# Expert units of a routed layer in the order first prompt tile, sample, second prompt tile

## What was changed

The units run as tile 0, tile 2, tile 1, eight heads each, with no alternation. The sums of tile 2 now share PSUM banks 0 to 3 with tile 0, and tile 1 has banks 4 to 7. The sums of tile 2 are added to X in the first step of tile 1, with the former activations of tile 2 as the buffer for one of the two copies across the halves; those of tile 1 are added after the last step. The transposed activations hold the columns of tile 0, tile 2 and tile 1 in that order in the first part of a layer (the sample's 64 columns in the middle), so the next layer's first projection takes tiles 0 and 2 (192 columns) early and tile 1 (128 columns) late, and each copy out of PSUM that had two pieces has three.

```diff
-ORDER = [(0, h) for h in range(PH)] + [(1, 0), (1, 1)]\
-    + [x for h in range(PH - 2) for x in ((2, h), (1, h + 2))] + [(2, PH - 2), (2, PH - 1)]
+SEQ_T = (0, 2, 1)
+PLACE = (0, 2, 1)
+ORDER = [(t, h) for t in SEQ_T for h in range(PH)]
...
-ACC = (0, 0, 4)
+ACC = (0, 4, 0)
+COLS = (slice(0, P), slice(P + DEC_SEQ, TOK), slice(P, P + DEC_SEQ))
+COLS2 = (slice(0, P), slice(2 * P, TOKD), slice(P, 2 * P))
...
-            norm_turn(0, 0, range(2))
-            first_ff(0, slice(0, SEQ))
-            norm_turn(0, 0, [2])
+            norm_turn(0, 0, [0, 2])
+            first_ff(0, slice(0, P + DEC_SEQ))
+            norm_turn(0, 0, [1])
...
                 pe.drain().then_inc(layer_done.sem, 1)
                 if l + 1 < DEPTH:
-                    first_ff(l + 1, slice(0, SEQ))
-                    norm_turn(l + 1, 0, [2])
+                    first_ff(l + 1, slice(0, P + DEC_SEQ))
+                    norm_turn(l + 1, 0, [1])
...
-                            act.activation(buf[:, c, h0:h0 + SEQ], src[:, 0:SEQ], ACT.Copy)
-                            act.activation(buf[:, c, s0:s0 + DEC_SEQ], src[:, SEQ:TOK], ACT.Copy)
+                            for t, to in enumerate((h0, h0 + P, s0)):
+                                act.activation(buf[:, c, to:to + COLS[t].stop - COLS[t].start], src[:, COLS[t]], ACT.Copy)
...
-                    if s + 1 == BEGIN_T[1]:
+                    if s + 1 == BEGIN_T[2]:
                         shift(0)
-                    if s == BEGIN_T[1] + 1:
+                    if s == BEGIN_T[2] + 1:
                         act.wait_ge(*x_done.at(l, 1))
                         squares([0])
-                    if s * GROUP == DONE_T[1]:
-                        shift(1)
-                    if s * GROUP == DONE_T[1] + 2 * GROUP:
+                    if s + 1 == BEGIN_T[1]:
+                        swap()
+                    if s == BEGIN_T[1] + 1:
                         act.wait_ge(*x_done.at(l, 2))
-                        squares([1])
+                        squares([2])
                 act.drain().then_inc(layer_done.sem, 1)
...
-                swap()
+                shift(1)
...
-                    if p == PICKS - 2:
-
-                        normed(l + 1, 0, 1)
...
+                    if s == BEGIN_T[2] + 3:
+                        normed(l + 1, 0, 0)
                     if s == BEGIN_T[1] + 3:
-                        normed(l + 1, 0, 0)
-                    if s == BEGIN_T[1]:
+                        normed(l + 1, 0, 2)
+                    if s == BEGIN_T[2]:
                         add_experts(l, 0)
                         dve.drain().then_inc(x_done.sem, 1)
+                        clear(2)
+                    if s == BEGIN_T[1] - 1:
+                        dve.wait_ge(*sc_ev.at(l, Q_BLOCKS))
                         clear(1)
-                    if s == BEGIN_T[2] - 1:
-                        dve.wait_ge(*sc_ev.at(l, Q_BLOCKS))
-                        clear(2)
-                    if s * GROUP == DONE_T[1] + GROUP:
-                        add_experts(l, 1)
+                    if s == BEGIN_T[1]:
+                        add_experts(l, 2)
                         dve.drain().then_inc(x_done.sem, 1)
...
-                add_experts(l, 2)
+                add_experts(l, 1)
                 fence()
-                dve.tensor_tensor_reduce(HN[2], X[:, 2, :], X[:, 2, :], 1.0, 0.0, ALU.mult, ALU.add, ss[:, 2:3])
+                dve.tensor_tensor_reduce(HN[1], X[:, 1, :], X[:, 1, :], 1.0, 0.0, ALU.mult, ALU.add, ss[:, 1:2])
                 dve.drain().then_inc(ss_ready.sem, 1)
-                normed(l + 1, 0, 2)
+                normed(l + 1, 0, 1)
```

More of the change, by code:

```diff
@@ L193, in build @@
         SHIFT = cut(D_MODEL)
-        SHIFT2 = cut(D_MODEL, at=0)
         W = sb("W", [P, SLOTS, KC, UNIT])
@@ L234, in build @@
         POOL_PARTS = ((POOL_HIST, SEQ, 0), (XQ_S + POOL_HIST, DEC_SEQ, SEQ))
+        POOL_COLS = ((POOL_HIST, COLS[0]), (POOL_HIST + P, COLS[1]), (XQ_S + POOL_HIST, COLS[2]))
         MT = cut(KC, 2 * P, at=0)
@@ L414, in build, with nth @@
         stored = landing("stored", 0)
+        def nth(n, t):
+            return n * TILES + (t if n else PLACE[t])
         def turn(h, t):
@@ L599, in _ @@
                     .then_inc(gain_in.sem, 16)
[L600 to L604, removed]
+            for t in SEQ_T:
+                sp.wait_ge(*hn_ready.at(DEPTH, nth(0, t) + 1))
+                if t < 2:
+                    sp.dma_start(y_prompt[0, t * P:(t + 1) * P, :], HN[t]).then_inc(stored.sem, 16)
+                else:
+                    sp.dma_start(y_sample[0], HN[2][0:DEC_SEQ, :]).then_inc(stored.sem, 16)
             sp.wait_ge(stored.sem, 3 * 16)
@@ L723, in norm_turn @@
                 for t in tiles:
-                    pe.wait_ge(*hn_ready.at(l, n * TILES + t + 1))
+                    pe.wait_ge(*hn_ready.at(l, nth(n, t) + 1))
                     for a in range(TURNS):
-                        done = (n * TILES + t) * TURNS + a
+                        done = nth(n, t) * TURNS + a
                         if done >= 2:
@@ L747, in qkv @@
                     if t < 2:
-                        i = pe.matmul(bank(n % 2, 0, 3 * HW), HT[:, c, t * P:(t + 1) * P], WQKV[par][:, c, :],
+                        i = pe.matmul(bank(n % 2, 0, 3 * HW), HT[:, c, COLS[t]], WQKV[par][:, c, :],
                                       start=c == 0, stop=c == KC - 1)
@@ L754, in qkv @@
                             i = pe.matmul(bank(n % 2, 0, 3 * HW)[k * CHUNK:(k + 1) * CHUNK],
-                                          HT[:, c, SEQ:SEQ + DEC_SEQ], WQKV[k][:, c, :],
+                                          HT[:, c, COLS[2]], WQKV[k][:, c, :],
                                           start=c == 0, stop=c == KC - 1, skip_group_check=True)
@@ L842, in rest_output @@
                     for c in range(KC):
-                        i = pe.matmul(two(bank(4 + u % 3, t * UNIT, (t + 1) * UNIT)), MT[:, c, t * P:(t + 1) * P],
+                        i = pe.matmul(two(bank(4 + u % 3, t * UNIT, (t + 1) * UNIT)), MT[:, c, (1 - t) * P:(2 - t) * P],
                                       W2[u % 2][:, :, c, :], start=c == 0, stop=c == KC - 1)
@@ L888, in rest_scores @@
                         i = pe.matmul(bank(5 + 2 * (h % 2), (2 * k + t) * P, (2 * k + t + 1) * P),
-                                      QS[:, k, t * P:(t + 1) * P], SKT[:, k, :], start=True, stop=True)
+                                      QS[:, k, (1 - t) * P:(2 - t) * P], SKT[:, k, :], start=True, stop=True)
                 i.then_inc(sc_ps.sem, 1)
@@ L1005, in first_ff @@
                         i.then_inc((ff_ps, w_used[FF_SLOT[0]])[k].sem, 1)
-            norm_turn(0, 0, range(2))
-            first_ff(0, slice(0, SEQ))
-            norm_turn(0, 0, [2])
+            norm_turn(0, 0, [0, 2])
+            first_ff(0, slice(0, P + DEC_SEQ))
+            norm_turn(0, 0, [1])
             for l in range(DEPTH):
                 pe.wait_ge(*nt_ev.at(l, TILES * TURNS))
-                first_ff(l, slice(SEQ, TOK))
+                first_ff(l, slice(P + DEC_SEQ, TOK))
                 def ff(u):
@@ L1053, in _ @@
                         pe.wait_ge(*pl_ev.at(l, c - 1))
-                    for a, n, at in POOL_PARTS:
-                        i = pe.matmul(bank(4 + c % 2, at, at + n), POOLW[:, c, :], SUMS[c][:, a:a + n],
+                    for a, to in POOL_COLS:
+                        i = pe.matmul(bank(4 + c % 2)[:, to], POOLW[:, c, :], SUMS[c][:, a:a + to.stop - to.start],
                                       start=True, stop=True)
@@ L1075, in _ @@
                         n = P if t < 2 else DEC_SEQ
-                        i = pe.transpose(bank(6 + hh % 2, t * P, t * P + n), OALL[0:n, t, hh, :], ident[0:n, 0:n])
+                        i = pe.transpose(bank(6 + hh % 2)[:, COLS[t]], OALL[0:n, t, hh, :], ident[0:n, 0:n])
                     i.then_inc(yt_ps.sem, 1)
@@ L1118, in _ @@
                         if s == BEGIN_T[t]:
-                            pe.wait_ge(*acc_clear.at(l, t + 1))
+                            pe.wait_ge(*acc_clear.at(l, PLACE[t] + 1))
                     if s + AHEAD < CHUNKS:
@@ L1143, in _ @@
                         pe.wait_ge(*x_done.at(l, 2))
-                        norm_turn(l + 1, 0, [0, 1])
+                        norm_turn(l + 1, 0, [0, 2])
                 pe.drain().then_inc(layer_done.sem, 1)
                 if l + 1 < DEPTH:
-                    first_ff(l + 1, slice(0, SEQ))
-                    norm_turn(l + 1, 0, [2])
+                    first_ff(l + 1, slice(0, P + DEC_SEQ))
+                    norm_turn(l + 1, 0, [1])
                 pe.wait_ge(*layer_done.at(l, 4))
@@ L1168, in turned @@
                 for t in tiles:
+                    to = (COLS2 if n else COLS)[t]
                     for a in range(TURNS):
[L1170 to L1173, removed]
+                        act.wait_ge(*nt_ps.at(l, nth(n, t) * TURNS + a + 1))
```

(48 more changed lines are left out.)

## The computation

```python
def peer(h, wq, subkeys, u, v):
    B, T, D = h.shape
    n = B * T
    hf = h.reshape(n, D)
    q = (hf @ wq).reshape(n, PEER_HEADS, 2, D_KEY // 2)      # 8 heads
    s = jnp.einsum('nhpd,pkd->nhpk', q, subkeys).astype(F32)  # 2 x 128 keys
    top_s, top_i = lax.top_k(s, PEER_TOPK)                    # 16
    cand = (top_s[:, :, 0, :, None] + top_s[:, :, 1, None, :]).reshape(n, PEER_HEADS, PEER_TOPK * PEER_TOPK)
    best_s, best_c = lax.top_k(cand, PEER_TOPK)
    ...
    idx = i1 * N_KEYS + i2
    gate = jax.nn.softmax(best_s, axis=-1).astype(h.dtype)
    ...
        act = jax.nn.gelu(jnp.einsum('nd,nhkd->nhk', xb, u[ib]), approximate=False)
        return jnp.einsum('nhk,nhkd->nd', gb * act, v[ib])

def layer(x, ...):
    ...
    x = x + m @ w_out
    x = x + peer(rmsnorm(x, norm2_g), peer_wq, peer_subkeys, peer_u, peer_v)
```

## Where the time went without the edit

| | |
|---|---|
| time, median of 3 runs | 2521.17 us |
| span of the profiled execution (its own time) | 2515.4 us |
| PE busy | 1900.7 us (76%) |
| DVE busy | 1588.1 us (63%) |
| POOL busy | 778.0 us (31%) |
| ACT busy | 677.1 us (27%) |
| DMA | 852.11 MB, mean 339 GB/s |
| indirect gathers (software queue) | 677.24 MB |

### Its profile

The page is one execution under the profiler, slowest core; times in us unless marked ns, Lnnn a source line. Parts: engine busy times, 40 slices in busy tenths (PEclk is TensorE's granted clock), DMA queues, the critical chain, the costliest instruction groups (busy, mean ns, idle before and its releaser), DMA issues.

```text
span 2515.4 us, 31102 instructions
## 1 busy us (share of the span) xinstructions
PE 1900.7 (76%) x10724; PEld 1080.3 (43%) x10724; DVE 1588.1 (63%) x4316; ACT 677.1 (27%) x1675; POOL 778.0 (31%) x831
## 2 busy tenths in 40 slices
PE   7999988888787655555599999899777875555554
PEld 6556876654343211111165568866443441111111
DVE  3644156556767787888636531665666678788886
ACT  2423033332213222222333221333322222222223
POOL 0122022333433344444202110232344434444441
PEclk9999999998888778777799999999899988777777
DMA  6135849999999999999742357699999999999996
GB/s 217 66 119 178 317 191 417 417 412 419 419 420 404 415 416 415 413 416 418 317 155 73 131 191 285 254 417 417 409 419 420 419 410 412 420 415 412 413 411 263
DMA packets 156764, 852.11 MB, mean 339 GB/s; under 512 B 19312, under 2 KB 39280, under 8 KB 72640
## 3 DMA queue, kind: packets, MB, share of 16 engines
q0 software_dynamic: 95280, 677.24, 65.2%
q1 hardware_dynamic: 61328, 172.89, 18.8%
HBM read 843.35 MB, written 6.71 MB: 338 GB/s over the span
## 4 chain that ended last, share of the span: by engine, by line
DMA 33%; PE 25%; DVE 12%; issue 8%; PEld 7%; PEldq 6%; POOL 5%; ACT 3%; DVEq 2%; ACTq 0%; SPq 0%; POOLq 0%
DMA MIX_RINGS<-in_peer_uv_dram,IDX 15%; DMA W<-in_peer_uv_dram,IDX 10%; DMA WQKV_E<-in_peer_uv_dram,IDX 7%; PE ps L748 7%; PEldq L992 5%; PEld ps L816 4%; PE ps L1022 3%; POOL MIX_RINGS L697 3%; PE ps L766 3%; DVE MIX_RINGS L1595 2%; DVEq L1436 2%; PE ps L754 2%; DVE W L1595 1%; POOL W L697 1%; PE ps L776 1%
## 5 line engine op out<-in xcount | busy, mean ns | idle before, releaser
L990 PE MATMUL ps<-MIX_RINGS,GC 64*64 64x512 f32 x3200 | 664.4, 756 | 229.8 <-ACT GC L1219 218.3
L697 POOL DMA_INDIRECT MIX_RINGS<-in_peer_uv_dram,IDX x400 | 430.9, 1077 | 768.2 <-PEq L992 450.4
L990 PE MATMUL ps<-W,GC 64*64 64x512 f32 x1456 | 406.6, 751 | 267.3 <-ACT GC L1219 262.1
L990 PEld LDWEIGHTS ps<-MIX_RINGS,GC 64*64 64x64 f32 x3200 | 158.7, 162 | 535.7 <-issue 284.5
L697 POOL DMA_INDIRECT W<-in_peer_uv_dram,IDX x182 | 200.2, 1100 | 410.9 <-PEq L992 361.7
L1595 DVE CUSTOM_DVE_ANT_0 MIX_RINGS<-MIX_RINGS 128x1024 f32<-128x1024 f32 x224 | 269.0, 1223 | 81.7 <-DMA MIX_RINGS<-in_peer_uv_dram,IDX 75.8
L1595 DVE CUSTOM_DVE_ANT_0 MIX_RINGS<-MIX_RINGS,WQKV_E 128x1024 f32<-128x1024 f32 x176 | 213.2, 1225 | 161.1 <-DMA MIX_RINGS<-in_peer_uv_dram,IDX 155.1
L1219 ACT ACTIVATE GC<-twins,WV 128x64 f32<-128x64 f32 x640 | 170.3, 336 | 533.8 <-DVEq L1608 533.8
L990 PEld LDWEIGHTS ps<-W,GC 64*64 64x64 f32 x1456 | 95.8, 163 | 485.8 <-ACT GC L1219 284.0
L1213 ACT ACTIVATE GV<-AV 128x4 f32<-128x4 f32 x160 | 32.9, 205 | 749.4 <-DVEq L1596 749.3
L1595 DVE CUSTOM_DVE_ANT_0 W<-W,MIX_RINGS 128x1024 f32<-128x1024 f32 x126 | 154.0, 1225 | 40.1 <-DMA W<-in_peer_uv_dram,IDX 31.8
(11 more groups left out here) (276 smaller groups left out, 2789.6 us busy)
## 6 DMA issues: line engine op xcount, KB each, us to landing
W<-in_merge_w_dram SPq DMA_DIRECT2D x40, 1024.0 KB, 5.0
W<-in_merge_w_dram SPq DMA_DIRECT2D x60, 512.0 KB, 14.5
WQKV_E<-in_qkv_w_dram SPq DMA_DIRECT2D x16, 1536.0 KB, 7.4
W<-in_query_w_dram SPq DMA_DIRECT2D x16, 1024.0 KB, 11.7
W<-in_w_in_dram SPq DMA_DIRECT2D x12, 1024.0 KB, 11.6
W<-in_query_w_dram SPq DMA_DIRECT2D x20, 512.0 KB
W<-in_out_w_dram SPq DMA_DIRECT2D x8, 1024.0 KB, 13.7
MIX_RINGS<-in_peer_uv_dram,IDX POOLq DMA_INDIRECT x400, 14.8
```

What stands on the lines that cost most here:

```text
L697: pool.indirect_dma_start(UV[r], None, table, bass.IndirectOffsetOnAxis(IDX[:, n % 2, j:j + 1], 0))\
L990: pe.matmul(ps[o:o + CHUNK, n:n + 512], w[r, :], v[r, d * 512:(d + 1) * 512], start=False, stop=False, skip_group_check=True)
```

## On the chip

The kernel now needs 0.7% more time.

The kernel takes 2538.66 us (median of 4 runs, 2537.16 to 2539.89), 17.2 us more than the kernel before beside it (2521.41 us). The ratio is 1.007, 95% interval [1.0058, 1.0081]: slower, by 0.70%. The profiled execution has a span of 2538.0 us, near the median; that of before (2515.4 us) lies 6 us under its median, so the two traces differ by 22.6 us, more than the medians do.

The account below looks back on a forecast made before the run. The prediction took the DMA to bound the expert part, with the DVE becoming the limit in the sample units. Per layer, 8 us lost less some 2 us saved gave +6 us, +12 us for two: 2533 us, range 2513 to 2556.

Parts of the forecast that it names:

- DVE against DMA per unit: Eight sample units in a row: 22.2 us of DVE against 20.4 us of DMA each, up to 14 us per layer.
- The lag: Sample stretch: 14 us of DVE excess, plus additions of 2.45 + 1.23 us and 6 us; about 24 us per layer.
- What the buffers hide: Expert part: twelve gather buffers hold 31 us of transfers and hide 16 us of DVE delay; 8 us lost per layer.
- The tail: Layer end: one pass and one addition less, about 2.5 us; late matmuls longer by under 1 us; some 2 us saved.
- The sum: Whole kernel: +6 us per layer, +12 us for two layers, giving 2533 us.
- The other side: Both layers: buffers hide the whole lag, only the tail counts, saving 4 to 6 us: 2516 us; chance of faster 0.15.

## Review

### Why the prediction was right, and which terms were off

**The main cause.** The change is 0.70% slower (17.2 us), because in the eight sample units in a row the DVE needs longer than the DMA, and the DMA then runs out of free buffers. A sample unit has half the picks of a prompt unit but the same routing work. The trace after the change shows 22.3 us per sample unit on the DVE, which no longer waits for gathers there (0.7 us in 770 to 990 us, 26.5 us before), against 8 x 2.55 = 20.4 us of DMA (plus, once per layer, 9 us for weights that move early in this stretch). With the DVE late, landed rows hold the buffers, and fewer gathers are under way at a time: their median time from issue to landing in this stretch falls from 14.7 to 10.7 us (largest group), and the DMA falls from 416 to 375 GB/s from 900 to 1000 us. With sample and second-prompt units in alternation again, new layout and tail kept, the ratio to the kernel before was 0.9994 [0.9981, 1.0007]; with the order of the change and two of the routing parts left out in the sample stretch it was 0.9991 [0.9981, 1.0001]. Each of the two takes the whole loss away, so the order costs by the DVE's work in that stretch and not by the layout.

**DVE against DMA per unit: right.** The forecast said 22.2 us for a sample unit, from 8 dot products and 12.5 us of routing, gates, weighting and drains per unit. Measured: 22.3 us in seven units.

**The lag: right in kind, too large.** The forecast put 3.7 us for the addition of the first tile's sums and 6 us for the sample's own on top of 14 us, a lag of 24 us per layer. Measured from the first sample pick to right behind the addition of the sample's sums, 68 picks took 198.2 and 200.7 us in the two layers, against 182.1 and 180.3 us for as many picks before the change: a lag of 16 and 20 us, which 12 picks later was down to 11 and 16 us. The forecast had counted the DMA's need by 2.55 us per pick, a figure from a later stretch; but 3.67 MB of weights move beside these gathers, so the DMA itself needs some 9 us more, and the DVE loses less against it. The addition of the sample's sums makes no loss by itself that the time shows: with it left in place and two of the routing parts left out, the ratio was 0.9991. But at the end of a stretch without any time to spare it costs most of its length: added 16 steps of four picks later, the kernel's ratio was 1.0023 [1.0011, 1.0035], so that some 12 of the 17 us came back by the ratios, and 8 us by the traces.

**What the buffers hide: the term that was mis-sized most.** The forecast let the twelve buffers hide 16 of the 24 us, 8 us lost per layer. In the traces the expert parts as a whole grew by 9.0 and 13.1 us, so of the lag of 16 and 20 us some 7 us were hidden. With the two routing parts left out, the dot products were 8 to 9 us late at the same place and the expert parts 3 to 4 us longer, so some 5 us were hidden. These sizes hold to a few us, as the single trace of before is a fast one. A buffer is taken from the issue of its gather until the PE has used it. By an estimate, with a median of 14.8 us from issue to landing and 2.55 us per pick, six of the twelve are being filled while the DMA is just kept full, and the step in work holds four more; so few are left to hide a lag. The forecast gave no reason for its 16 us. Its lag, too large, and its hiding, too large, nearly cancel: 24 - 16 = 8 us forecast, 11 us measured on average. The direction rests on the right mechanism; that the size came out so near is in part luck.

**The tail: right in kind, a part of it useless.** The forecast saved 2 us per layer. At the end of the kernel, from the last dot product on, it saved 2.6 us (20.9 to 18.3). Between the layers the time from the last dot product to the next projection's first matmul got only 1.1 us shorter (26.8 to 25.7): the work on the tile ends sooner, but the PE then waits 2.1 us for weights whose loads start only after the experts' end. The forecast did not look at what else the next stage waits for. The late matmuls, expected to lengthen, got shorter (6.20 to 3.81 us).

**The sum.** Forecast +12 us, measured +17.2 us. By the traces: +9.0 and +13.1 us in the expert parts, -2.6 us at the end, and +3.1 us elsewhere, nearly all of it between the last dot product of the first layer and the first of the second (355.4 to 358.2 us). The four other kernels with the new layout (one experiment each) show 354.2 to 356.9 us there, so this span scatters by some 3 us under the same layout. The trace of before is 6 us under its median, hence 22.6 us between the traces.

**The other side.** The way to a faster kernel in the forecast was that the buffers hide the whole lag and the shorter tail counts. They didn't; with the loss taken away (0.9994 and 0.9991) both intervals still reach to 1.000, so the tail's gain, if any, is within the noise.

The Trainium skill, "Perfetto Trace Analysis", section "Optimization Strategy", says that where the most-contended engine changes over time, interleaving the regimes may improve performance. This case agrees, read backwards: the change took an interleaving apart, and putting one back brought the ratio to the kernel before from 1.007 to 0.9994.

### What to carry to other kernels

When units of different size share a fixed cost on one engine, compute that engine's need against the DMA's for each run of like units, not as an average: an engine with 80% busy time in the mix (it waited for gathers in only 12.5% of the time) was the limit as soon as the short units stood in a row. Buffers that are mostly needed to keep the DMA full hide only a part of a lag (some 7 of 16 to 20 us here, with twelve buffers of 2.55 us each), so extra work at the end of such a run is largely paid (8 to 12 us here for two additions of 6 us), while the same work 16 steps later, where the DVE had time to spare, cost little. Before an interleaving is taken apart for a shorter tail, see what the next stage waits for besides the tail.

### What the runs showed of the hardware

The 32 matmuls of the late columns took 6.20 us with 64 columns each before the change, at a mean granted clock of 0.59 (1267 to 1273.5 us; 0.5 is the lower level of 1.2 GHz, 1.0 the upper of 2.4 GHz), and 3.81 us with 128 columns each after it, at 1.00 (1274 to 1278 us). The clock alone doesn't explain it. At 1.00 the same 32 matmuls took 7.15 us with 256 columns (before), 5.44 us with 192 and 3.81 us with 128 (both after), 1.6 to 1.7 us for each 64 columns; by that line, an estimate, 64 columns would take 2.1 to 2.2 us at 1.00 and 3.7 us at 0.59. What makes up the other 2.5 us no run here shows; the weight loads beside these matmuls were busy for 6.30 of the 6.50 us. Before its late columns the PE had, in both kernels, run the early columns of the same projection, waited for the addition and the norm, and transposed the tile.
